# An encoder with top-2-of-8 experts: expert tokens gathered by TensorE transposes with a permutation matrix per token tile, split into two parts afterwards

### Which function is being tuned?

```python
D_MODEL, SEQ, D_FF, N_EXPERTS, TOP_K = 1024, 256, 3584, 8, 2

def swiglu(h, w_gate, w_up, w_down):
    a = jnp.einsum('btd,df->btf', h, w_gate)
    u = jnp.einsum('btd,df->btf', h, w_up)
    return jnp.einsum('btf,fd->btd', jax.nn.silu(a) * u, w_down)

def moe_swiglu(h, router, w_gate, w_up, w_down):
    logits = jnp.einsum('btd,de->bte', h, router).astype(jnp.float32)
    top_v, top_i = lax.top_k(logits, TOP_K)
    top_w = jax.nn.softmax(top_v, axis=-1)
    gates = jnp.sum(jax.nn.one_hot(top_i, N_EXPERTS, dtype=jnp.float32) * top_w[..., None], axis=-2)
    out = jnp.zeros_like(h)
    for e in range(N_EXPERTS):
        out = out + gates[..., e:e + 1] * swiglu(h, w_gate[e], w_up[e], w_down[e])
    return out

# layer two, and the end
h = h + conv_mixer(rms_norm(h, conv_norm), conv_w_in, conv_kernel, conv_w_out)
h = h + moe_swiglu(rms_norm(h, moe_norm), router, w_gate, w_up, w_down)
out = rms_norm(h, final_norm)[:, N_META:]
```

### Which lines change?

The tokens are no longer split before the gather. `hn` holds them whole in float32, and for each of the two tiles of 128 tokens there is a full permutation matrix `perm` that brings this expert's tokens of the tile to the first 64 places. Eight transposes per tile against `perm` in the place of the identity, 16 in all, write both tiles' tokens to PSUM. They stand after the last hidden block has been turned, and nothing is gathered earlier in the pass. ScalarE then makes the high part from the first 64 places of each tile, one instruction per tile, and VectorE the low part with two subtractions that wait for the high ones. The 128 slots of a pass are now 64 for each tile; the loop makes 16 passes if an expert has more than 64 tokens in one tile. The places are counted by a few more small products and VectorE instructions ahead of the loop. The diff, without declarations:

```diff
     Q_MOE = 2 * G_MOE
     LEAD = 4
     M_LEAD = 2
+    HALF = P // 2
     N_BANDS = 3 * len(WINDOWS) + 6
     BEHIND = 5
     assert PASS_S % RING == 0 and KF % RING == 0
...
 
-        hn_hi = place("hn_hi", A_AH, [P, TT, D], F32R)
-        hn_lo = place("hn_lo", A_AL, [P, TT, D], F32R)
-        xg_hi = place("xg_hi", A_AH + 8192, [P, KD, P], F32R)
-        xg_lo = place("xg_lo", A_AL + 8192, [P, KD, P], F32R)
+        hn = place("hn", A_AH, [P, TT, D], F32)
+        perm = place("perm", A_AL, [P, TT, P], F32)
+        xg_hi = place("xg_hi", A_AH + 8192, [P, KD, TT, HALF], F32R)
+        xg_lo = place("xg_lo", A_AL + 8192, [P, KD, TT, HALF], F32R)
         mT_hi = place("mT_hi", A_AH + 12288, [P, 4, P], F32R)
         mT_lo = place("mT_lo", A_AL + 12288, [P, 4, P], F32R)
         y_hi = place("y_hi", A_AH + 14336, [P, D], F32R)
         y_lo = place("y_lo", A_AL + 14336, [P, D], F32R)
-        pick = place("pick", A_AH + 18432, [P, TT, P], F32R)
+        pick = place("pick", A_AH + 18432, [P, TT, P], F32)
         pickT = place("pickT", A_AH + 19456, [P, TT, P], F32R)
         xg32 = place("xg32", A_NH, [P, KD, SEQ], F32)
         racc = place("racc", A_XN, [P, TT, D], F32)
...
             a_pass = expert_slot.count(slot)
             return 16 * (dense + a_pass * ahead + expert_slot[:j + 1].count(slot)) + 16 * a_pass * t
 
+        def gathered_in(tt):
+            bank = G_BANK[tt]
+            return ps[:, bank:bank + 2, :].rearrange("p b (k t) -> p (b k) t", t=P)[:, :, 0:HALF]
+
         def up_step(s):
             return 0 if s == 0 else 12 * s - 4
 
                     pool.tensor_tensor(ssq[:, 0, :], xn[:, 0:NS] if c == 1 else ssq[:, 0, :],
                                        xn[:, c * T:c * T + NS], ALU.add).then_inc(sum_done, 1)
 
+            pool.wait_ge(sub_done, 2 * G_CI)
+            pool.memset(pick[:, :, :], 0.0).then_inc(pick_zero, 1)
             pool.wait_ge(sub_done, Q_MOE)
             pool.memset(y_hi[:, :].bitcast(F32), 0.0).then_inc(arena_zero, 1)
             pool.memset(y_lo[:, :].bitcast(F32), 0.0).then_inc(arena_zero, 1)
...
-                nc.scalar.activation(hn_hi[:, tt, 512 * h:512 * h + 512], ps[:, HT_BANK[i], :],
-                                     ACT.Copy, scale=rstd[:, tt:tt + 1]).then_inc(hn_hi_done, 1)
+                nc.scalar.activation(hn[:, tt, 512 * h:512 * h + 512], ps[:, HT_BANK[i], :],
+                                     ACT.Copy, scale=rstd[:, tt:tt + 1]).then_inc(hn_done, 1)
             residual_out(2)
             residual_out(3)
             act.wait_ge(logit_gap, 1)
             act.dma_start(gfin[:, :], final_norm.rearrange("(a d) -> a d", a=1).to_broadcast([P, D])).then_inc(final_in, 16)
 
             def gathered(t):
-                act.wait_ge(gath_ready, 3 * t + 1)
-                nc.scalar.activation(xg_hi[:, :, :], ps[:, 6:8, :], ACT.Copy).then_inc(xg_hi_done, 1)
+                for tt in range(TT):
+                    act.wait_ge(gath_ready, TT * t + tt + 1)
+                    nc.scalar.activation(xg_hi[:, :, tt, :], gathered_in(tt), ACT.Copy).then_inc(xg_hi_done, 1)
 
             def y_high(t):
 
...
             for tt in range(TT):
                 nc.vector.tensor_scalar(oh1[:, tt, :], iota[:, 0:E], ixf[:, tt, 0:1], None, ALU.is_equal)
                 link(nc.vector.tensor_scalar(oh2[:, tt, :], iota[:, 0:E], ixf[:, tt, 1:2], None, ALU.is_equal))
-            nc.vector.tensor_tensor(mask[:, :, :], oh1[:, :, :], oh2[:, :, :], ALU.add).then_inc(mask_done, 1)
+            link(nc.vector.tensor_tensor(mask[:, :, :], oh1[:, :, :], oh2[:, :, :], ALU.add))
+            nc.vector.tensor_scalar(rest[:, :, :], mask[:, :, :], -1.0, 1.0, ALU.mult, ALU.add).then_inc(mask_done, 1)
             link(nc.vector.tensor_tensor(gw[:, 0, :], mx[:, :, 1], mx[:, :, 0], ALU.subtract))
             nc.vector.tensor_tensor(gw[:, 0, :], gw[:, 0, :], rstd, ALU.mult).then_inc(logit_gap, 1)
 
-            def normed_lo(i):
-                tt, h = TURNS[i]
-                at_ = slice(512 * h, 512 * h + 512)
-                dve.wait_ge(hn_hi_done, i + 1)
-                nc.vector.scalar_tensor_tensor(out=hn_lo[:, tt, at_], in0=ps[:, HT_BANK[i], :],
-                                               scalar=rstd[:, tt:tt + 1], in1=hn_hi[:, tt, at_].bitcast(F32),
-                                               op0=ALU.mult, op1=ALU.subtract).then_inc(hn_lo_done, 1)
-
-            normed_lo(0)
-
             dve.wait_ge(mask_done, 1)
             dve.wait_ge(pos_ready, 1)
-            link(nc.vector.scalar_tensor_tensor(out=rank[:, :, :], in0=ps[:, 6, 32:32 + TT * E].rearrange("p (a e) -> p a e", a=TT),
-                                                scalar=1.0, in1=mask[:, :, :], op0=ALU.add, op1=ALU.mult))
-            nc.vector.tensor_scalar(slot_of[:, :, E:2 * E], rank[:, :, :], -1.0 - P, None, ALU.add)
-            link(nc.vector.tensor_scalar(slot_of[:, :, 0:E], rank[:, :, :], -1.0, None, ALU.add))
+
+            def counted(at_):
+                return ps[:, 6, at_:at_ + TT * E].rearrange("p (a e) -> p a e", a=TT)
+
+            nc.vector.scalar_tensor_tensor(out=rank[:, :, :], in0=counted(32), scalar=1.0, in1=mask[:, :, :],
+                                           op0=ALU.add, op1=ALU.mult)
+            link(nc.vector.scalar_tensor_tensor(out=rest[:, :, :], in0=counted(64), scalar=1.0, in1=rest[:, :, :],
+                                                op0=ALU.add, op1=ALU.mult))
+            nc.vector.tensor_scalar(slot_of[:, :, 0:E], rank[:, :, :], -1.0, None, ALU.add)
+            link(nc.vector.scalar_tensor_tensor(out=place_of[:, :, 0:E], in0=rank[:, :, :], scalar=-1.0, in1=rest[:, :, :],
+                                                op0=ALU.add, op1=ALU.add))
 
             def make_pick(t):
                 for tt in range(TT):
-                    ins = nc.vector.tensor_scalar(pick[:, tt, :], iota[:, :], slot_of[:, tt, bass.ds(t, 1)], None,
-                                                  ALU.is_equal)
+                    nc.vector.tensor_scalar(perm[:, tt, :], iota[:, :], place_of[:, tt, bass.ds(t, 1)], None, ALU.is_equal)
+                for tt in range(TT):
+                    ins = nc.vector.tensor_scalar(pick[:, tt, tt * HALF:(tt + 1) * HALF], iota[:, 0:HALF],
+                                                  slot_of[:, tt, bass.ds(t, 1)], None, ALU.is_equal)
                 ins.then_inc(pick_done, 1)
 
+            dve.wait_ge(pick_zero, 1)
             make_pick(0)
 
             dve.wait_ge(count_ready, 1)
-            link(nc.vector.tensor_reduce(cmax, ps[:, 7, 0:E], AX_X, ALU.max))
-            link(nc.vector.tensor_scalar(cmax, cmax, float(P), float(E), ALU.is_gt, ALU.mult))
+            link(nc.vector.tensor_reduce(cmax, ps[:, 7, 0:TT * E], AX_X, ALU.max))
+            link(nc.vector.tensor_scalar(cmax, cmax, float(HALF), float(E), ALU.is_gt, ALU.mult))
             nc.vector.tensor_scalar(npass[:, :], cmax, float(E), None, ALU.add).then_inc(route_done, 1)
-            for i in range(1, 2 * TT):
-                normed_lo(i)
+            nc.vector.tensor_scalar(slot_of[:, :, E:2 * E], rank[:, :, :], -1.0 - HALF, None, ALU.add)
+            link(nc.vector.tensor_scalar(rest[:, :, :], place_of[:, :, 0:E], float(HALF), -float(P), ALU.is_ge, ALU.mult))
+            link(nc.vector.scalar_tensor_tensor(out=place_of[:, :, E:2 * E], in0=place_of[:, :, 0:E], scalar=float(HALF),
+                                                in1=rest[:, :, :], op0=ALU.add, op1=ALU.add))
+            link(nc.vector.tensor_copy(place_of[:, :, 2 * E:20], place_of[:, :, 0:20 - 2 * E]))
 
             dve.wait_ge(gap_exp, 1)
...
                                                in1=gates[:, tt, :], op0=ALU.mult, op1=ALU.add).then_inc(gates_done, 1)
 
             def gathered(t):
-                for h, bank in enumerate((0, 3)):
-                    dve.wait_ge(gath_ready, 3 * t + 2 + h)
-                    nc.vector.tensor_copy(xg_lo[:, 4 * h:4 * h + 4, :],
-                                          ps[:, bank, :].rearrange("p (k t) -> p k t", k=4)).then_inc(xg_lo_done, 1)
+                for tt in range(TT):
+                    dve.wait_ge(xg_hi_done, TT * t + tt + 1)
+                    nc.vector.tensor_tensor(xg_lo[:, :, tt, :], gathered_in(tt), xg_hi[:, :, tt, :].bitcast(F32),
+                                            ALU.subtract).then_inc(xg_lo_done, 1)
 
             def y_low(t):
                 for h in range(2):
...
                         dve.wait_ge(pickT_done, 1 + t + 1)
                         nc.vector.tensor_copy(slot_gate, ps[:, 3, TT * P:TT * P + 1]).then_inc(slot_gate_done, 1)
                         make_pick(t + 1)
-                    if r == PASS_S + 0:
+                    if r == PASS_S + 1:
                         gathered(t + 1)
                     lo(Q_MOE + r, turns)
                 y_low(t)
...
             for tt in range(TT):
-                o = ps[:, 6, 32 + tt * E:32 + (tt + 1) * E]
```

(73 more changed lines are left out.)

### What does the profiler show before the change?

How to read it: one execution, slowest core, us unless ns; L and a number is a source line. 1 busy time by engine, 2 the same in 40 slices (tenths; PEclk the granted TensorE clock), 3 DMA queues, 4 the chain that set the end, 5 groups by cost and what they waited for, 6 DMA issues and landing times.

```text
span 1426.2 us, 21990 instructions
## 1 busy us (share of the span) xinstructions
PE 1399.9 (98%) x7681; PEld 1206.6 (85%) x7681; DVE 1132.5 (79%) x1204; ACT 929.8 (65%) x1058; POOL 21.2 (1%) x47
## 2 busy tenths in 40 slices
PE   8999999999999999999999999999999999999997
PEld 6899999999988888887888888788878878887885
DVE  3866664487588879888887988888798889879886
ACT  4645444343477767767776777677687767767774
POOL 2100000000000000000000000000000000000000
PEclk9999999999989999999999999999999999999999
DMA  8555554645469998998999899989989998998990
GB/s 269 179 187 181 183 186 177 207 148 181 173 253 352 367 351 316 355 376 327 329 368 357 312 359 364 351 321 364 346 309 356 379 350 317 361 357 308 364 337 29
DMA packets 205176, 417.46 MB, mean 293 GB/s; under 512 B 7556, under 2 KB 53700, under 8 KB 205140
## 3 DMA queue, kind: packets, MB, share of 16 engines
q1 hardware_dynamic: 204996, 416.44, 80.9%
q10 hardware_dynamic: 144, 0.52, 0.1%
HBM read 415.89 MB, written 1.05 MB: 292 GB/s over the span
## 4 chain that ended last, share of the span: by engine, by line
PE 96%; DVE 2%; ACT 1%; issue 1%; DMA 0%; ACTq 0%; SPq 0%; DVEq 0%
PE ps L1173 22%; PE ps L1171 21%; PE ps L1172 21%; PE ps L954 8%; PE ps L956 8%; PE ps L955 8%; PE ps L1144 2%; PE ps L1205 2%; DVE w_lo L666 1%; PE ps L988 1%; PE ps L1162 1%; PE ps L1163 1%; ACT w_hi L475 1%; DMA tok<-x 0%; PE ps L990 0%
## 5 line engine op out<-in xcount | busy, mean ns | idle before, releaser
L666 DVE TENSOR_TENSOR w_lo<-raw,w_hi 128x1024 fp32r<-128x1024 f32 x792 | 917.6, 1219 | 58.4 <-ACT w_hi L475 56.8
L475 ACT ACTIVATE w_hi<-raw 128x1024 fp32r<-128x1024 f32 x792 | 794.4, 1057 | 119.3 <-PE ps L1173 81.5
L1171 PE MATMUL ps<-w_hi,xg_hi 128*128 128x512 f32 x896 | 356.2, 398 | 6.6 <-DVE w_lo L666 6.6
L1173 PE MATMUL ps<-w_hi,xg_lo 128*128 128x512 f32 x896 | 354.9, 396 | 0.0
L1172 PE MATMUL ps<-w_lo,xg_hi 128*128 128x512 f32 x896 | 353.1, 394 | 0.0
L1171 PEld LDWEIGHTS ps<-w_hi,xg_hi 128*128 128x128 f32 x896 | 168.7, 188 | 46.6 <-issue 9.6
L1172 PEld LDWEIGHTS ps<-w_lo,xg_hi 128*128 128x128 f32 x896 | 168.9, 188 | 38.7
L1173 PEld LDWEIGHTS ps<-w_hi,xg_lo 128*128 128x128 f32 x896 | 168.5, 188 | 37.5
L954 PE MATMUL ps<-n_hi,w_hi 128*128 128x258 f32 x656 | 188.0, 287 | 2.6 <-DVE n_lo L673 2.6
L955 PE MATMUL ps<-n_lo,w_hi 128*128 128x258 f32 x656 | 186.4, 284 | 0.0
L956 PE MATMUL ps<-n_hi,w_lo 128*128 128x258 f32 x656 | 186.2, 284 | 0.0
(11 more groups left out here) (163 smaller groups left out, 1019.7 us busy)
## 6 DMA issues: line engine op xcount, KB each, us to landing
raw<-moe_w_gate SPq DMA_DIRECT2D x112, 1024.0 KB, 6.4
raw<-moe_w_up SPq DMA_DIRECT2D x112, 1024.0 KB, 7.2
raw<-moe_w_down SPq DMA_DIRECT2D x112, 1024.0 KB, 7.2
raw<-dense_w_gate SPq DMA_DIRECT2D x14, 1024.0 KB, 4.9
raw<-dense_w_up SPq DMA_DIRECT2D x14, 1024.0 KB, 5.0
raw<-dense_w_down SPq DMA_DIRECT2D x14, 1024.0 KB, 4.9
raw<-conv_w_in SPq DMA_DIRECT2D x12, 1024.0 KB, 5.1
raw<-conv_w_out SPq DMA_DIRECT2D x4, 1024.0 KB, 4.9
```

Of the source, the lines that this page charges most:

```text
L475: nc.scalar.activation(w_hi[:, q % RING, :], raw_sub(q), ACT.Copy).then_inc(hi_done, 1)
L666: nc.vector.tensor_tensor(w_lo[:, q % RING, :], raw_sub(q), w_hi[:, q % RING, :].bitcast(F32), ALU.subtract).then_inc(lo_done, 1)
L1171: mm(o, tok_hi, wh, start=first, stop=False)
L1173: return mm(o, tok_lo, wh, start=False, stop=last_one)
```

### How long did it take before?

| | |
|---|---|
| time, median of three (us) | 1424.74 (1424.28 to 1426.85) |
| the profiled execution: its own time, and its span (us) | 1426.85 as slowest of the three, 1426.2 |
| TensorE matmul busy | 1399.9 us, 98% |
| TensorE weight load busy | 1206.6 us, 85% |
| VectorE busy | 1132.5 us, 79% |
| ScalarE busy | 929.8 us, 65% |
| chain of work that ended last | TensorE 96%, VectorE 2%, ScalarE 1% |
| HBM | 415.89 MB read, 292 GB/s over the span |

### Did it help?

Run time went down by 1.1%.

The changed kernel took 1410.67 us (median of four, 1406.97 to 1413.26) beside 1424.51 us of the kernel before (median of four, 1424.23 to 1426.85). The ratio is 0.9893 with a 95% interval of 0.9873 to 0.9914, so the change makes the kernel 13.8 us faster.

What follows compares the result with a forecast made beforehand. The prediction took TensorE to bound the expert loop. From 1424.74 us it subtracted 13.9 us in the loop and 0.7 us ahead of it, giving 1410.1 us; it predicted 1410.3 us, range 1407 to 1416 us.

Steps and rivals of the forecast that it cites:

- What bounds the loop: In the expert loop TensorE was busy 127.05 of 128 us, so what is cut from its order ends the kernel earlier.
- What the high gather costs: In each pass, removing the gather of the high part was to save 1.74 us, 13.9 us in the loop.
- The cost of a transpose: In the pass, each of the 16 float32 transposes was to cost 0.11 us, as the low gathers they replace.
- The transposes cover the split of the hidden block: Behind the turns, 16 transposes still cover making the hidden low part, which ends 0.16 us before the down product starts.
- The serial splits stay off the path: After the transposes, two ScalarE then two VectorE instructions were to end about 0.9 us before the down product does.
- VectorE's smaller slack and a DMA share: In a pass, VectorE has less slack and the DMA share rises from 0.95 to 0.96, which should still hold.
- Ahead of the loop: Before the first pass, longer count and later pick cost about 1 us, one low-clock gather falls away; net 0.7 us less.
- The doubling of the passes: In the loop, over 64 tokens of an expert in one tile adds eight passes, about 2430 us; held unlikely.

### Why was the prediction right, and where its sum was short?

**What bounds the loop: right.** TensorE was named as the engine that sets the time in the expert loop, so that what leaves its order ends the kernel earlier. With 16 transposes put back into each pass of the changed kernel, where the high gather had stood, it took 1425.5 us beside 1409.6 us without them and 1426.5 us of the kernel before, and each pass grew by 1.67 us. The main cause of the gain is therefore this: 16 small TensorE instructions fewer in each of eight passes, in a loop where TensorE has almost no idle time. A pass went from 127.11 to 125.14 us.

**What the high gather costs: the right mechanism, mis-sized.** The term of the sum was 1.74 us per pass, 13.9 us in all, read as the distance over the gather less one normal distance. A pass became 1.97 us shorter, 15.8 us in all. With the high gather moved behind the last turn a pass of the kernel before went only from 127.11 to 127.07 us while the way from the turns to the down product grew by 1.79 us, so the 16 had cost 1.83 us at their old place. Of the 0.09 us that the term was short, the timeline of before shows 0.06: behind the gather the first down product is followed by the second after 0.29 us (1273.97 to 1274.26) and not after 0.23, which the reading left out. The other 0.14 us of a pass are what the prediction took as nothing. The 16 transposes reach the first down product 0.07 us sooner than the 16 products that they replace (2.10 against 2.17 us after the turns) and the second 0.04 us sooner (2.42 against 2.46), and the wait for a low weight part fell from 6.6 to 6.0 us in seven passes, 0.09 us each.

**The cost of a transpose: right.** 0.11 us was foretold for a 128x128 transpose of float32. With 16 more in each pass of the changed kernel they cost 1.67 us, 0.10 us each. Each is shown with 273 ns, since a shown duration holds the pipeline and says nothing of the distance. Of the distance the Trainium skill says, in "TensorE: Matmul & The Clock Gate" under "Back-to-back issue gap", that the spacing in a stream is set by weight load and product together, pipelined. Its 81 ns for 128 columns is under what these float32 ones take here, and the measurement decides. The Trainium skill, in "Perfetto Trace Analysis" under "Transposes", advises to make a logical transpose with the transpose operation and not with a standard product; at the same place the 16 transposes cost 1.67 us and the 16 products 1.83 us per pass, 0.10 against 0.11 us each, so the trace agrees but the kind of the operation gave little, and the gain is that one set of 16 does the work of two.

**The transposes cover the split of the hidden block: right.** In the changed kernel the low part is ready 0.14 us before the down product starts, and TensorE has no idle time there. In the kernel before it was 0.22 us (1281.56 to the product's start at 1281.78); the 0.16 us of the prediction reach only to the product's weight load at 1281.72. When eight of the transposes were moved ahead of the down products of the step before, the down product started at the same distance from the turns (2.09 us), TensorE waited 0.62 us per pass for the low part, and a pass took 0.89 us more (1417.6 us for the kernel, 8.0 us more).

**The serial splits stay off the path: right.** They were put at about 0.9 us before the end of the down product. The trace shows them ending 0.95 us before its last instruction starts, and 1.18 to 1.20 us before the first product of the next pass. VectorE's smaller slack and a DMA share of 0.97, a little over the foretold 0.96, brought no new wait.

**Ahead of the loop: the net near, both parts too small.** Foretold were about 1 us for the longer count and 0.7 us of net gain. From the first scaled block to the start of the gather it is 4.60 us before (385.91 to 390.51) and 6.37 us after (383.76 to 390.13), a cost of 1.8 us; from there to the first expert product 6.89 and 4.54 us, a gain of 2.35 us. The net is 0.6 us, and it depends on the clock. In the changed kernel the granted clock fell to 0.5 of full speed, 1.2 GHz, while the 16 transposes ran. In the kernels with 16 transposes added and with eight moved it fell between 389 and 390 us, before they began, and the same instructions ahead of the loop took 11.63 us in place of 10.91; the gain ahead of the loop was gone.

**The doubling of the passes did not come.** Both kernels run eight passes: the products by `w_hi` and `xg_hi` are 896 in each. No expert has more than 64 tokens in a tile.

**The time itself is closer than the sum deserves.** The sum foretold 14.6 us less, the traces hold 16.3 us. The medians gave 13.8 us in one set of runs and 16.9 us in another, on executions of the changed kernel that spread by 6 to 8 us. So the forecast of 1410.3 us against 1410.7 us holds the size of the effect within some 2 us, and its last digits are chance.

### What carries over to other kernels?

Where float32 data go through TensorE as parts only to be moved, move them whole, by transposes against a permutation matrix, and split them afterwards; in a loop bound by TensorE each 128x128 instruction saved is worth its distance to the next (0.11 us here), not its shown duration (0.27 us). Put what must remain where TensorE would wait anyhow: behind the last turn half of the 16 transposes are free, at the old place of the high gather none. When the gain is one per cent, take the length of the repeated pass from the traces as well as the medians; it agreed within 0.04 us between two traces of the same kernel while the medians' difference moved by 3 us.

### What did the runs show of the hardware that I had not expected?

The clock fell although TensorE had been busy for most of the time before. Windows of the kernel before, and then of the changed one, with the granted clock as the third number from the end:

```profile
380.00:390.00 10.00, 9.37 (x80) 8.96 (x79) 6.15 (x25) 6.03 (x12) 2.24 (x3) 1.00 0.09 10
390.00:400.00 10.00, 9.49 (x38) 8.98 (x39) 6.66 (x19) 8.07 (x10) 0.00 (x0) 0.52 0.66 254
...
390.00:390.30 0.30, 0.00 (x0) 0.00 (x0) 0.30 (x2) 0.30 (x1) 0.00 (x0) 1.00 0.77 300
390.40:390.60 0.20, 0.09 (x1) 0.09 (x1) 0.17 (x3) 0.20 (x1) 0.00 (x0) 0.50 0.84 348
```

```profile
390.00:400.00 10.00, 8.26 (x33) 6.85 (x34) 7.87 (x17) 7.25 (x10) 0.00 (x0) 0.66 0.55 188
```

In the kernel before TensorE was busy for 9.37 of the 10 us up to 390 us. Its longest wait there was 0.70 us, ahead of the first gather product at 390.51, and the clock fell in it: the granted clock is 1.00 from 390.0 to 390.3 us and 0.50 from 390.4 to 390.6 us. From 391 to 400 us it was 0.50, which is 1.2 GHz, while nearly all of the 32 gather products and the first expert products ran; from 401 us it was 1.00, which is 2.4 GHz. In the changed kernel it was 0.50 from 391 to 397 us and 1.00 from 398 us; the expert products began 2.7 us earlier there. An expert product starts 0.43 us after the last at the low level and 0.23 us at the high one.

Where exactly the clock falls is not fixed: between 389 and 390 us in the three kernels with gathers moved or added, between 390 and 391 us in the traces of the kernel before and of the changed one, and between 392 and 393 us when the changed kernel ran again, for nearly the same instructions. What makes whole executions of one kernel differ by up to 8 us stays open: the mean granted clock doesn't order them (1410.38 us at 0.997, 1406.28 us at 0.993), and only one execution of each set has a trace.
